# The gate product of the per-layer embedding, second half tile by tile, in a two-block network on one core

**Profile.** The page is one execution under the profiler, slowest core; times in us unless marked ns, Lnnn a source line. Parts: engine busy times, 40 slices in busy tenths (PEclk is TensorE's granted clock), DMA queues, the critical chain, the costliest instruction groups (busy, mean ns, idle before and its releaser), DMA issues.

```text
span 2961.9 us, 33817 instructions
## 1 busy us (share of the span) xinstructions
PE 2781.3 (94%) x13072; PEld 2000.4 (68%) x13072; DVE 1576.2 (53%) x1973; ACT 1153.7 (39%) x1506; POOL 240.4 (8%) x232
## 2 busy tenths in 40 slices
PE   7988899999999999999799989999989988999998
PEld 4855665566655555666487678888867757888887
DVE  6557654566655545666345654344464465434445
ACT  4342313455544434555232243223352274322334
POOL 1054720000000000000100000000000000000000
PEclk9998989999999999999999989999999988999999
DMA  7244749999999999999832133332322201233210
GB/s 243 77 139 143 269 162 398 407 416 415 416 415 413 416 363 368 418 419 418 339 127 93 57 121 118 95 101 93 107 78 79 86 1 51 89 96 100 92 50 29
DMA packets 163339, 615.97 MB, mean 208 GB/s; under 512 B 15349, under 2 KB 33795, under 8 KB 112644
## 3 DMA queue, kind: packets, MB, share of 16 engines
q1 hardware_dynamic: 149232, 571.39, 51.2%
q0 software_dynamic: 9840, 30.78, 3.0%
q10 hardware_dynamic: 4100, 11.59, 1.0%
HBM read 596.88 MB, written 25.43 MB: 210 GB/s over the span
## 4 chain that ended last, share of the span: by engine, by line
PE 43%; DVE 5%; ACT 1%; DMA 1%; issue 1%; DVEq 0%; SPq 0%; ACTq 0%
PE ps L274 43%; DVE arena L194 2%; ACT arena L239 1%; DMA arena<-row_scratch 1%; DVE arena_r L205 1%; PE ps L292 1%; DVE H L194 1%; DVE arena L217 0%; DVE ring_r L480 0%; ACT wunits L470 0%; PE ps L286 0%; DVE arena L213 0%; DVE ring L221 0%; DVE arena L205 0%; ACT arena_r L239 0%
## 5 line engine op out<-in xcount | busy, mean ns | idle before, releaser
L274 PE MATMUL ps<-arena_r,wunits 128*128 128x512 f32 (+1 forms) x3520 | 1100.4, 394 | 14.3 <-DVE arena_r L205 5.9
L480 DVE TENSOR_TENSOR ring_r<-ring,wunits 128x1024 fp32r<-128x1024 f32 (+1 forms) x513 | 615.1, 1221 | 650.9 <-ACT wunits L470 638.8
L470 ACT ACTIVATE wunits<-ring 128x1024 fp32r<-128x1024 f32 (+1 forms) x513 | 529.3, 1049 | 727.2 <-PE ps L274 696.0
L274 PEld LDWEIGHTS ps<-arena_r,wunits 128*128 128x128 f32 x3520 | 664.0, 190 | 160.3 <-issue 12.0
L274 PE MATMUL ps<-arena_r,ring_r 128*128 128x512 f32 (+1 forms) x1760 | 688.5, 391 | 0.0
L274 PE MATMUL ps<-wunits,arena_r 128*128 128x512 f32 x1792 | 510.5, 397 | 3.7 <-ACT wunits L470 3.7
L274 PEld LDWEIGHTS ps<-wunits,arena_r 128*128 128x128 f32 x1792 | 333.2, 188 | 89.2 <-ACT wunits L470 11.1
L274 PEld LDWEIGHTS ps<-arena_r,ring_r 128*128 128x128 f32 x1760 | 334.3, 190 | 70.1
L274 PE MATMUL ps<-ring,arena 128*64 128x512 f32 (+2 forms) x1408 | 351.2, 585 | 15.1 <-issue 5.7
L274 PE MATMUL ps<-arena 128*64 128x512 f32 (+10 forms) x1500 | 258.0, 424 | 31.9 <-DVE BPT L194 6.4
L274 PE MATMUL ps<-ring_r,arena_r 128*128 128x512 f32 x716 | 238.1, 394 | 18.1 <-DVE ring_r L480 17.4
(11 more groups left out here) (189 smaller groups left out, 1881.8 us busy)
## 6 DMA issues: line engine op xcount, KB each, us to landing
ring<-in_w_gu SPq DMA_DIRECT2D x163, 1024.0 KB, 15.9
ring<-in_w_down SPq DMA_DIRECT2D x125, 1024.0 KB, 15.2
arena<-in_w_gu SPq DMA_DIRECT2D x93, 1024.0 KB, 15.1
ring<-in_w_ada SPq DMA_DIRECT2D x48, 512.0 KB, 5.4
ring<-in_ffn_w_gate SPq DMA_DIRECT2D x44, 512.0 KB, 3.7
ring<-in_ffn_w_up SPq DMA_DIRECT2D x44, 512.0 KB, 3.7
ring<-in_ffn_w_down SPq DMA_DIRECT2D x40, 512.0 KB, 3.7
ring<-in_diff_w_qkv SPq DMA_DIRECT2D x24, 512.0 KB, 3.7
```

The source lines that it names most:

```text
L274: ins = self.e.matmul(o, l_, r_, start=start, stop=stop, skip_group_check=True)
L470: q.inc(q.e.activation(h, raw, ACT.Copy), (st.tag, "hi", i))
L480: q.inc(q.e.tensor_tensor(lo, raw, h.bitcast(F32), ALU.subtract), (st.tag, "lo", i))
```

**Timings so far.**

- time, median of 3 runs: 2971.95 us (2967.3 to 2974.1)
- span of the profiled execution: 2961.9 us
- TensorE matmul busy: 2781.3 us, 94% of the span
- VectorE busy: 1576.2 us, 53%
- ScalarE busy: 1153.7 us, 39%
- `conv_lo` (VectorE, 128x1024): 1221 ns each
- `conv_hi` (ScalarE, 128x1024): 1049 ns each

**Reference program.**

```python
def second_block(x, p, ...):
    for i in range(2):
        h = x_after_mixer                  # retention and S5, or differential attention
        h = h + swiglu(rms_norm(h, norm_ffn[i]), ffn_w_gate[i], ffn_w_up[i], ffn_w_down[i])
        gate = jax.nn.sigmoid(rms_norm(h, norm_ple[i]) @ ple_w_gate[i])     # 512x1024 @ 1024x1024
        h = h + (p[i] @ ple_w_proj[i]) * gate                               # 512x256 @ 256x1024
    return rms_norm(h, final_norm)

def rms_norm(x, gain):
    return x * lax.rsqrt(jnp.mean(x * x, axis=-1, keepdims=True) + 1e-6) * gain
```

**Change tried.** The gate product's second half goes tile by tile: each output tile takes all four units, then the next tile begins. VectorE and ScalarE finish one tile while the next is multiplied; in the first embedding (which has a `gain`) the conversion of the following product's units is woven in with the last tile's work. The sums of squares move from after unit 0 to after unit 1 of every product that uses `beside_*` (both feed-forwards, both embeddings, the first product of the attention), and what follows them from after unit 1 to after unit 2. The last row tiles are taken in another order (first halves of all four, then second halves, the sums ahead of the last), and each has a staging tile of its own.

```diff
@@ -3142,9 +3142,9 @@
 
     def beside_pe(p, tag):
         def f(i):
-            if i == 0:
+            if i == 1:
                 sums_pe(p, tag)
-            if i == 1:
+            if i == 2:
                 b = p.bank(("rms", tag))
                 p.wait_ge(*dve("dg", tag))
                 p.claim(("rms", tag))
@@ -3844,32 +3844,63 @@
 
     def ple_pe(p, l):
         dense_pe(p, X, ("proj", l), [512, 512], lambda k: (pp[0][:, k, :], pp[1][:, k, :], dve("pt", l, k)), 2)
-        dense_pe(p, X, ("pgate", l), [512, 512], hn(f"ple{l}"), 8, between=beside_pe(p, f"ple{l}"))
+        dense_pe(p, X, ("pgate", l), [512], hn(f"ple{l}"), 8, between=beside_pe(p, f"ple{l}"))
+        by_tiles_pe(p, X, ("pgate", l), 1, hn(f"ple{l}"), 8, none)
+
+    def all_but(conv, i_):
+
+        return lambda q, st, i: conv(q, st, i) if i != i_ else None
 
     def ple_act(q, l, nxt, gain):
-        squares, carried = carried_act(q, nxt, None), carried_act(q, nxt, gain)
-
-        def ev_g(c, m):
-            kk = 4 * c + m
-            if c and m == 3 and gain is not None:
-
-                q.wait_ge(*pe(("pgate", l), 1, 3))
-                for k in range(4):
-                    high_act(q, nxt, gain, k)
+        squares = carried_act(q, nxt, None)
+
+        def sigmoid(kk):
             q.wait_ge(*dve("pgate in", l, kk))
             q.act(SG[:, kk, :], SG[:, kk, :], ACT.Sigmoid, ("pgate", l, kk))
-            if c == 0 and m:
-                squares(c, m - 1)
-            if c == 0 and m == 3:
-                squares(c, m)
-            if c and m == 3:
-                for x in range(4):
-                    carried(1, x)
+
+        def ev_g(c, m):
+            if m == 3:
+                conv_hi(q, X, q.u + 3 + NUNIT)
+            sigmoid(m)
+            if m == 3:
+                for k in range(4):
+                    squares(0, k)
 
         dense(q, conv_hi, X, [512, 512], 2, leave_as(q, ("proj", l), lambda c, m: PJ[:, c * 4 + m, :], ACT.Copy))
-        dense(q, conv_hi, X, [512, 512], 8, ev_g, between=beside_act(q, f"ple{l}"))
+        dense(q, all_but(conv_hi, q.u + 3 + NUNIT), X, [512], 8, ev_g, between=beside_act(q, f"ple{l}"))
+
+        def unit_and_highs(n):
+
+            conv_hi(q, X, q.u + NUNIT + n)
+            q.wait_ge(*X.used(q.u + n))
+            for k in (2 * n, 2 * n + 1):
+                if k == 7:
+                    squares(1, 3)
+                high_act(q, nxt, gain, k)
+
+        sigmoid(4)
+        for m in (1, 2):
+            sigmoid(4 + m)
+            squares(1, m - 1)
+        if gain is None:
+            squares(1, 2)
+            sigmoid(7)
+            squares(1, 3)
+        else:
+            unit_and_highs(0)
+            squares(1, 2)
+            unit_and_highs(1)
+            sigmoid(7)
+            unit_and_highs(2)
+            unit_and_highs(3)
+        q.u += 4
 
     def ple_dve(v, l, nxt, gain):
+        def gate_in(kk):
+            v.wait_ge(*pe(("pgate", l), kk // 4, kk % 4))
+            v.tt(SG[:, kk, :], bank_of((("pgate", l), kk // 4, kk % 4))[:, :], RB, ALU.mult, ("pgate in", l, kk))
+            v.free((("pgate", l), kk // 4, kk % 4))
+
         def gated(kk):
             v.wait_ge(*act("pgate", l, kk))
             v.wait_ge(*act(("proj", l), kk // 4, kk % 4))
@@ -3877,31 +3908,50 @@
             v.tt(hk(kk), hk(kk), SG[:, kk, :], ALU.add, ("resid", nxt, kk))
 
         def ev_g(c, m):
-            kk = 4 * c + m
-            v.wait_ge(*pe(("pgate", l), c, m))
-            v.tt(SG[:, kk, :], bank_of((("pgate", l), c, m))[:, :], RB, ALU.mult, ("pgate in", l, kk))
-            v.free((("pgate", l), c, m))
-            if c == 0:
-                if m:
-                    gated(kk - 1)
-                if m > 1:
-                    carried_dve(v, nxt, None, kk - 2)
-                if m == 3:
-                    gated(kk)
-                    carried_dve(v, nxt, None, kk - 1)
-                    carried_dve(v, nxt, None, kk)
-            elif m == 3:
-                if gain is not None:
-                    for k in range(4):
-                        low_dve(v, nxt, gain, k)
-                for k in range(4, 8):
+            gate_in(m)
+            if m == 2:
+                gated(0)
+            if m == 3:
+                conv_lo(v, X, v.u + 3 + NUNIT)
+                for k in range(1, 4):
                     gated(k)
-                    if k > 4:
-                        carried_dve(v, nxt, gain, k - 1)
-                carried_dve(v, nxt, gain, 7)
+                    carried_dve(v, nxt, None, k - 1)
+                carried_dve(v, nxt, None, 3)
 
         dense(v, conv_lo, X, [512, 512], 2, none)
-        dense(v, conv_lo, X, [512, 512], 8, ev_g, between=beside_dve(v, f"ple{l}"))
+        dense(v, all_but(conv_lo, v.u + 3 + NUNIT), X, [512], 8, ev_g, between=beside_dve(v, f"ple{l}"))
+
+        gate_in(4)
+        for m in (1, 2):
+            gate_in(4 + m)
+            gated(3 + m)
+            if m == 2:
+                carried_dve(v, nxt, None, 4)
+        gated(6)
+        carried_dve(v, nxt, None, 5)
+        if gain is None:
+            carried_dve(v, nxt, None, 6)
+            gate_in(7)
+            gated(7)
+            carried_dve(v, nxt, None, 7)
+        else:
+            conv_lo(v, X, v.u + NUNIT)
+            low_dve(v, nxt, gain, 0)
+            low_dve(v, nxt, gain, 1)
+            carried_dve(v, nxt, None, 6)
+            conv_lo(v, X, v.u + NUNIT + 1)
+            low_dve(v, nxt, gain, 2)
+            gate_in(7)
+            low_dve(v, nxt, gain, 3)
+            conv_lo(v, X, v.u + NUNIT + 2)
+            low_dve(v, nxt, gain, 4)
+            gated(7)
+            low_dve(v, nxt, gain, 5)
+            conv_lo(v, X, v.u + NUNIT + 3)
+            low_dve(v, nxt, gain, 6)
+            carried_dve(v, nxt, None, 7)
+            low_dve(v, nxt, gain, 7)
+        v.u += 4
 
 
 
@@ -4183,14 +4233,14 @@
 
 
 
-    ob_ = [a(9216, 1024), a(10240, 1024)]
+    ob_ = [a(9216, 1024), a(10240, 1024), a(0, 1024), a(1024, 1024)]
     dgo = a(8192, 1024, 128)
 
     def out_tiles_pe(p):
-        for t in range(4):
-            for h in range(2):
+        for h in range(2):
+            for t in range(4):
                 name = ("tile out", t, h)
-                b = p.bank(name)
+                b = p.bank(name, at=p.banks["ssq", "fin2"] if h and t == 3 else None)
                 for k in range(4):
                     p.wait_ge(*dve("resid", "fin2", 4 * h + k))
                     p.wait_ge(*dve("gains out"))
@@ -4198,8 +4248,8 @@
                         p.claim(name)
                     p.mm(PB[b][:, k * 128:(k + 1) * 128], hk(4 * h + k)[:, t * 128:(t + 1) * 128], dgo[:, 4 * h + k, :],
                          k == 0, k == 3, name if k == 3 else None)
-            if t == 0:
-                sums_pe(p, "fin2")
+                if h and t == 2:
+                    sums_pe(p, "fin2")
 
     def gains_dve(v):
         for k in range(8):
@@ -4210,9 +4260,7 @@
         for t in range(4):
             q.wait_ge(*dve("root", "fin2"))
             q.wait_ge(*pe("tile out", t, 1))
-            if t >= 2:
-                q.wait_ge(s_out[t % 2], 16)
-            q.act(ob_[t % 2][:, 512:1024], bank_of(("tile out", t, 1))[:, :], ACT.Copy, ("tile out", t),
+            q.act(ob_[t][:, 512:1024], bank_of(("tile out", t, 1))[:, :], ACT.Copy, ("tile out", t),
                   scale=rtn[:, 2 * t:2 * t + 1])
             q.free(("tile out", t, 1))
 
@@ -4220,9 +4268,7 @@
         root_dve(v, "fin2")
         for t in range(4):
             v.wait_ge(*pe("tile out", t, 0))
-            if t >= 2:
-                v.wait_ge(s_out[t % 2], 16)
-            v.ts(ob_[t % 2][:, 0:512], bank_of(("tile out", t, 0))[:, :], rtn[:, 2 * t:2 * t + 1], None, ALU.mult, None,
+            v.ts(ob_[t][:, 0:512], bank_of(("tile out", t, 0))[:, :], rtn[:, 2 * t:2 * t + 1], None, ALU.mult, None,
                  ("tile out", t))
             v.free(("tile out", t, 0))
 
@@ -4379,7 +4425,7 @@
         for t in range(4):
             s.wait_ge(*act("tile out", t))
             s.wait_ge(*dve("tile out", t))
-            s.e.dma_start(out[0, t * 128:(t + 1) * 128, :], ob_[t % 2]).then_inc(s_out[t % 2], 16)
+            s.e.dma_start(out[0, t * 128:(t + 1) * 128, :], ob_[t]).then_inc(s_out[t % 2], 16)
         for s_ in s_out:
             s.wait_ge(s_, 32)
 ```

**Estimate beforehand.** TensorE, 94% busy, was taken to bound the kernel. Gains of 8 to 9 us after the first embedding, 7 at the end and 2 to 3 at feed-forwards made about 18.5: 2953.5 us, 2946 to 2961 in 8 cases of 10.

**After the run.** The edit saved 0.69% of the run time.

The changed kernel takes 2949.0 us (median of 4 runs, 2947.97 to 2951.03) against 2970.65 us for the kernel before in the same comparison: ratio 0.9931, 95% interval 0.9914 to 0.9949, so 21.65 us faster by the medians. The profiled executions differ by less, 15.8 us (spans 2961.9 and 2946.1), because the profiled run before was a quick one: in a stretch whose code is the same in all five kernels of this document, one of the early sums of squares in the second block's input norms starts at 1490.06 us before, at 1495.04 after, and at 1494.84 to 1497.33 in the three kernels of the experiments. So the stages are compared one by one, each from one landmark on TensorE to the next.

The account below looks back on a forecast made before the run.

Parts of the forecast that it names:

- First embedding, 8 to 9 us forecast: After the first embedding: sums one unit later give TensorE two units to fill VectorE's stretch; 8 to 9 us gained.
- the count of VectorE's work: After the first embedding: last tile's work, four conversions, low parts and residuals, about 15 us from last matmul to last sum.
- About 4 us of TensorE's idling were to stay: After the first embedding: two units, about 11 us, fill VectorE's about 15 us, so about 4 us of idling stay.
- the loss of clock was to shrink: After the first embedding: the low clock cost some 2 us before; less of that loss was expected, within the 8 to 9.
- The prediction's opening picture: Ends of both embeddings: taken tile by tile, only the last tile's work stands after the last matmul.
- The end, 7 us forecast: End of the program: first halves of the row tiles fill TensorE while one tile is finished; 7 us gained.
- The sums were put at about 7 us: End of the program: the sums come at about 7 us, where 9.9 us of VectorE work stood before them.
- the last eviction was put at about 11.5: End of the program: the last eviction comes at about 11.5 us, against 19.8 us after the gate product before.
- the stores were to take 1 to 2 us longer: End of the program: four stores follow closely and may take 1 to 2 us longer.
- The feed-forwards, 2 to 3 us forecast: Both feed-forwards: later sums remove a 1.4 us wait ahead of the second and probably one like it ahead of the first; 2 to 3 us.
- a way to end slower: Second half's first tile waits for conversions, weight slots held some 12 us longer: 12 us lost twice, about 2977 us; slower 0.03.

Follow-up runs that it names:

- the three kernels of the experiments: The changed kernel with one part undone in each: sums back after unit 0, 2961.96 us; gate product as before, 2959.32 us; old row tiles, 2946.74 us.

**Why the prediction was right in its sum, and where its terms were off.**

**The main cause.** TensorE did the same matmuls with less waiting: in the first embedding the wait ahead of the sums of squares fell from 9.07 to 0.39 us and the stretch from 209.67 to 201.28 us; the last 68.58 us fell to 61.29. Undoing parts one at a time gives each stretch a table of its own, one profile for each entry:

| first embedding, us | sums after unit 0 | sums after unit 1 |
|---|---|---|
| second half by units | 209.67 | 205.06 |
| second half tile by tile | 209.38 | 201.28 |

| from the second gate product to the end, us | old row tiles | new row tiles |
|---|---|---|
| second half by units | 68.58 | 67.25 |
| second half tile by tile | 63.90 | 61.29 |

In the first embedding the later sums are the main cause (4.6 us alone, 8.1 with the tiles); the tile-by-tile order is worth 0.3 us alone and 3.8 with the later sums. With the sums early or late the order brings them 1.4 us closer to the last gate matmul (16.7 to 15.3 us); the rest of the difference is mainly clock, about 1 us lost with the sums early and some 2 us won with them late. At the end it is the other way: the tile-by-tile order brings 4.7 to 6.0 us, the new row tiles 1.3 to 2.6. With the sums put back early in every product the whole kernel took 2961.96 us, with the gate product put back by units 2959.32, with the change 2949.0.

**First embedding, 8 to 9 us forecast, 8.4 measured.** The step that held is the count of VectorE's work: about 15 us from the last gate matmul to the last sum, 15.3 in the trace, because the next product's four conversions come to lie there. Two sizes within the step were off and nearly cancelled, so that the closeness of the sum is in part luck. About 4 us of TensorE's idling were to stay; it was 2.87 us (2.06 ahead of the next product, 0.39 ahead of the sums, and a new wait of 0.42 ahead of the matmuls that follow from the sums). And the loss of clock was to shrink by 1.1 to 2.1 us (8 to 9 less 6.9 of idling); it shrank by 0.8, as the clock was 0.53 over 5.4 us before and 0.68 over 5.4 us after, that is 2.5 against 1.7 us of full-speed time. The two go together: the unit at the lower clock took longer and so filled part of the wait. The prediction's opening picture, that tile by tile only the last tile's work stands behind the last matmul, holds only at the end of the program: in the first embedding the order alone made the series 1.4 us shorter and the stretch 0.3 us.

**The end, 7 us forecast, 7.3 measured.** The sums were put at about 7 us after the gate product and started at 6.1; the last eviction was put at about 11.5 and ended at 10.9 (19.8 before); the stores were to take 1 to 2 us longer and took 1.7 (4.7 us from the last eviction to the end, after 3.1).

**The feed-forwards, 2 to 3 us forecast, 4.9 measured.** This is the term that was too small. The wait of 1.45 us ahead of the sums was there in both before, as supposed, and in neither after. But its cost was more than its length: ahead of the second feed-forward the clock of the kernel before fell to 0.50 shortly after the wait, as these windows show (1.7 us of full-speed time lost), and the stretch gained 3.34 us; the first one gained 1.53 us. The two waits and that clock make 4.6 us. Stretches of 400 us and more differ by 2 to 3 us between profiles of the same code, so the two gains are rough, the waits themselves are not. But all five profiles point one way: the first of these stretches took 663.10 and 665.10 us in the two kernels with the sums after unit 0, against 659.67 to 661.78 in the three with them after unit 1; from the first attention matmul to the second gate product it was 529.16 and 530.49 against 523.90 to 527.14. The lines are the kernel before's, the two waits and then the windows behind the second:

```profile
1784.26 1.05 PE L274 MATMUL ps<-KC,arena 128*128 128x2 f32 x8 [1.45 <-DVE arena L194]
...
2522.80 1.05 PE L274 MATMUL ps<-KC,arena 128*128 128x2 f32 x8 [1.45 <-DVE arena L194]
```

```profile
2523.00:2525.00 2.00, 2.00 (x13) 1.76 (x13) 2.00 (x2) 0.00 (x0) 0.00 (x0) 0.87 0.71 242
2525.00:2527.00 2.00, 2.00 (x6) 1.58 (x5) 1.48 (x7) 0.21 (x1) 0.00 (x0) 0.50 0.00 0
2527.00:2529.00 2.00, 2.00 (x8) 1.58 (x7) 0.05 (x1) 0.00 (x0) 0.00 (x0) 0.78 0.00 0
```

**The other side.** The prediction named a way to end slower: the first tile of the second half, which needs all four units at once, waits for their conversion, and the weights' buffers, held longer, starve the next product. No such wait appeared: TensorE's timeline after lists no wait between 2156.61 and 2202.33, nor in the second gate product, and in the product that follows the first it lists only the three waits told above.

**The sum.** The terms of the prediction make 17 to 19 us, 18.0 in the middle; 18.5 was written. The medians differ by 21.65 us, and the stretches touched by the change give 1.5 + 8.4 + 3.3 + 7.3 = 20.5 us in the profiles, of which the feed-forwards bring 4.9 where 2 to 3 were forecast. The time, 2949.0 us, lies within the range of 2946 to 2961, 4.5 us under the point; 1.3 us of that is the kernel before itself, with a median of 2970.65 us in this comparison and 2971.95 in the one that the prediction started from.

**What to carry to other kernels.**

When a reduction at the end of one product is needed by the next, look first at where the busy engine stops for it: moving that step one unit of work later cost only a wait of 0.42 us in the first embedding here, and it gained more in the first embedding than a new order of the product. Count what else the engine off the critical path must do in the same stretch (here four conversions that the new order pushed there, so that the series went only from 16.7 to 15.3 us); if its series stays about as long, give the busy engine work to hide it. Where nothing follows that could fill the gap, as at the end of this program, finishing tile by tile shortens the series itself, here from 9.9 to 5.0 us.

**What the runs showed of the hardware.**

A short wait of TensorE may or may not cost clock. A wait of 1.45 us ahead of the first feed-forward's sums left the clock at 1.00 in the kernel before (1784 to 1800 us); the same wait there (1.44 us) in the changed kernel with the sums put back to after unit 0 was followed by these windows:

```profile
1791.90:1794.00 2.10, 2.08 (x13) 1.90 (x14) 2.10 (x2) 1.28 (x1) 0.00 (x0) 1.00 1.09 352
1794.00:1796.00 2.00, 2.00 (x7) 1.57 (x6) 1.48 (x7) 0.21 (x1) 0.00 (x0) 0.51 0.71 224
1796.00:1798.00 2.00, 2.00 (x7) 1.54 (x7) 0.17 (x1) 0.00 (x0) 0.00 (x0) 0.63 0.01 2
```

The clock fell while the engine was already at work again. Likewise 1.84 us after the gate product left 1.00 in the kernel before (2200.6 to 2206.5) and 0.71 over 5.8 us in the changed kernel with the gate product put back by units. The two levels behind these means are 1.2 and 2.4 GHz; a window at 0.50 to 0.54 lies wholly or nearly so at the lower one. The Trainium skill, on the page "TensorE: Matmul & The Clock Gate", in Part 1 on the clock gate, says of a kernel's start that how many matmuls run slow differs from run to run of one kernel. The pairs of clocks above show the like in mid-kernel, between two kernels that do the same work around the wait; whether two runs of one kernel differ so, no run here shows.

Where the clock fell after one such wait, the loss was the same each time, 1.7 us of full-speed time: 0.71 over 5.8 us after 1.84 us with the gate product put back by units, 0.68 over 5.4 us after 2.06 us with the change, and the windows behind the two feed-forward waits shown. In the one case of a second such wait shortly behind the first the loss was larger: with the gate product put back by units, the wait of 2.04 us that ended 15 us after the one of 1.84 us was followed by a clock of 0.69 over 11 us (2221 to 2232 us), 3.4 us of full-speed time. A single wait of 1.4 to 2 us is thus best carried in a forecast as its length and up to 2 us more.
